# Three small moves in a two-block transformer kernel: residual scaling on GpSimd, two more warm-up products, constants later, output by pieces

## The edit

- `hidden_lo` scales tile k of the residual behind hidden chunk 6 + 2k (chunks 6, 8, ..., 20) in the last feed-forward, and no longer behind chunk k (0 to 7).
- The four loads of constants, all issued before the first hidden chunk so far, are issued behind chunks 8, 12 and 16 of the first feed-forward.
- TensorE does 10 products of zeros at the start, where it did 8.
- The output in memory is one contiguous array for token half 0, and one contiguous piece for each of the three stores of token half 1; the host puts the pieces together.

```diff
+X_FIRST = FC - 2 * KC          # FC = 22, KC = 8
...
+        def second_out(first, end):
+            return out[1].rearrange("p c -> (p c)")[first * P:end * P].rearrange("(p c) -> p c", p=P)
...
-            sp.dma_start(out[:, 0, :], out_tok[:, 0, :]).then_inc(stored, 16)
+            sp.dma_start(out[0], out_tok[:, 0, :]).then_inc(stored, 16)
             sp.wait_ge(out_ready, 2)
-            sp.dma_start(out[:, 1, 512:768], out_tok[:, 1, 512:768]).then_inc(stored, 16)
+            sp.dma_start(second_out(512, 768), out_tok[:, 1, 512:768]).then_inc(stored, 16)
             sp.wait_ge(out_ready, 3)
-            sp.dma_start(out[:, 1, 768:D], out_tok[:, 1, 768:D]).then_inc(stored, 16)
+            sp.dma_start(second_out(768, D), out_tok[:, 1, 768:D]).then_inc(stored, 16)
...
-            def hidden_lo(e, scale_x=False):
+            def hidden_lo(e, parts=range(FC), scale_x=False):
                 if scale_x:
                     pool.wait_ge(x_factor_made, 1)
-                for f in range(FC):
+                for f in parts:
                     pool.wait_ge(hid_hi_done, FC * e + f + 1)
...
-                    if scale_x and f < KC:
-                        nc.gpsimd.tensor_tensor(x[:, f, :], x[:, f, :], x_factor[:], ALU.mult).then_inc(x_scaled, 1)
+                    if scale_x and f >= X_FIRST and (f - X_FIRST) % 2 == 0:
+                        k = (f - X_FIRST) // 2
+                        nc.gpsimd.tensor_tensor(x[:, k, :], x[:, k, :], x_factor[:], ALU.mult).then_inc(x_scaled, 1)
             add_squares(0)
+            hidden_lo(0, range(0, 8))
             pool.dma_start(const[:, 0:NCONST], const_in).then_inc(const_loaded, 16)
+            hidden_lo(0, range(8, 12))
             pool.dma_start(rows[:], rows_in).then_inc(rows_loaded, 16)
             pool.dma_start(pool_w[:], pool_w_in).then_inc(pool_loaded, 16)
+            hidden_lo(0, range(12, 16))
             pool.dma_start(sgu_w[:], sgu_w_in).then_inc(sgu_loaded, 16)
-            hidden_lo(0)
+            hidden_lo(0, range(16, FC))
...
-                    act.dma_start(out[:, 1, 0:512], out_tok[:, 1, 0:512]).then_inc(stored, 16)
+                    act.dma_start(second_out(0, 512), out_tok[:, 1, 0:512]).then_inc(stored, 16)
...
-WARM = 8
+WARM = 10
```

More of the change, by code:

```diff
@@ L2066 @@
     args = [nc.dram_tensor(k, v.shape, F32, kind="ExternalInput").ap() for k, v in arrays.items()]
-    args.append(nc.dram_tensor("out", (P, TT, D), F32, kind="ExternalOutput").ap())
+    args.append(nc.dram_tensor("out", (TT, P, D), F32, kind="ExternalOutput").ap())
     build(nc, *args)
@@ L2070 @@
     y = r.results[0]["out"]
-    return y.transpose(1, 0, 2).reshape(1, S, D)
+    flat = y[1].reshape(-1)
+    second = [flat[a * P:b * P].reshape(P, b - a) for a, b in ((0, 512), (512, 768), (768, D))]
+    return np.concatenate([y[0], np.concatenate(second, 1)]).reshape(1, S, D)
```

## The computation

```
x = x + 0.5 * swiglu(rms_norm(x, g1), w_gate, w_up, w_down)        # block 1, feed-forward 0
x = x + concat(attention(x), pooled(x)) @ w_out                    # block 1, mixer
x = x + 0.5 * swiglu(rms_norm(x, g2), w_gate, w_up, w_down)        # block 1, feed-forward 1
x = x + 0.5 * swiglu_2(rmsnorm(x, g1), w_in, w_out)                # block 2, feed-forward 2
x = x + hybrid_mixer(rmsnorm(x, gm), ...)                          # block 2, mixer
x = x + 0.5 * swiglu_2(rmsnorm(x, g2), w_in, w_out)                # block 2, feed-forward 3, the last
return rmsnorm(x, final_norm)
def swiglu(x, g, u, d): return (silu(x @ g) * (x @ u)) @ d
```

## The kernel as it stood

| what | value |
|---|---|
| median of three runs | 1052.18 us (1052.0 to 1052.93) |
| the profiled execution's own time | 1055.91 us |
| its span in the profile | 1054.1 us |
| PE busy | 1046.1 us, 99% of the span |
| DVE, ACT, POOL busy | 777.8, 616.0, 190.9 us |
| mean granted TensorE clock | 0.998 |
| chain that ended last | PE 99% |

### One profiled run, no edit

One profiled execution on the slowest core, in us unless ns is written; L12 is line 12 of the kernel. 1 busy time (PEld: TensorE's weight loads), 2 busy tenths in 40 slices (PEclk: granted clock), 3 DMA queues, 4 the chain that ended last, 5 costly groups with the idle time before them and its releaser, 6 DMA issues.

```text
span 1054.1 us, 17418 instructions
## 1 busy us (share of the span) xinstructions
PE 1046.1 (99%) x6040; PEld 915.0 (87%) x6040; DVE 777.8 (74%) x1117; ACT 616.0 (58%) x947; POOL 190.9 (18%) x208
## 2 busy tenths in 40 slices
PE   9999999999999999999999999999999999999997
PEld 7888888888888888888888888888888888888886
DVE  6876667799896776678776667788987778866543
ACT  7756544466775554557556445755665566655542
POOL 2211130110211111101111100233311032311100
PEclk9999999999999999999999999999999999999999
DMA  7865565454365555565555564655465555655551
GB/s 278 305 196 193 188 197 185 163 189 147 114 215 195 195 198 184 181 210 188 197 197 187 180 207 150 226 181 191 161 219 195 198 169 198 218 190 187 177 189 73
DMA packets 56577, 200.51 MB, mean 190 GB/s; under 512 B 6416, under 2 KB 6672, under 8 KB 56400
## 3 DMA queue, kind: packets, MB, share of 16 engines
q1 hardware_dynamic: 55584, 196.37, 55.7%
q0 software_dynamic: 656, 3.18, 0.8%
q10 hardware_dynamic: 288, 0.31, 0.1%
HBM read 198.78 MB, written 1.05 MB: 190 GB/s over the span
## 4 chain that ended last, share of the span: by engine, by line
PE 99%; DMA 0%; DVE 0%; ACT 0%; issue 0%; DVEq 0%
PE pair L1546 54%; PE pair L1547 27%; PE pair L1540 5%; PE pair L1542 5%; PE pair L1541 5%; PE pair L1897 0%; PE pair L1812 0%; PE pair L1840 0%; DMA w_raw<-stream 0%; PE pair L1765 0%; PE pair L1603 0%; PE pair L1821 0%; PE pair L1798 0%; PE pair L1618 0%; PE pair L1774 0%; PE pair L1755 0%
## 5 line engine op out<-in xcount | busy, mean ns | idle before, releaser
L1546 PE MATMUL pair<-x_hl,w_hi 128*128 128x512 f32 x1792 | 615.8, 391 | 0.7 <-DVE x_hl L976 0.6
L970 DVE TENSOR_TENSOR w_lo<-w_raw,w_hi 128x1024 fp32r<-128x1024 f32 x367 | 459.1, 1255 | 204.7 <-ACT w_hi L540 204.4
L540 ACT ACTIVATE w_hi<-w_raw 128x1024 fp32r<-128x1024 f32 x367 | 383.8, 1055 | 232.7 <-PE pair L1547 183.6
L1547 PE MATMUL pair<-x_hl,w_lo 128*128 128x256 f32 x1792 | 496.6, 277 | 0.0
L1546 PEld LDWEIGHTS pair<-x_hl,w_hi 128*128 128x128 f32 x1792 | 337.2, 188 | 73.9 <-issue 2.1
L1547 PEld LDWEIGHTS pair<-x_hl,w_lo 128*128 128x128 f32 x1792 | 337.2, 188 | 0.1
L1546 PE MATMUL pair<-wide,w_hi 128*128 128x512 f32 x720 | 245.3, 389 | 0.0
L1547 PE MATMUL pair<-wide,w_lo 128*128 128x256 f32 x720 | 198.7, 276 | 0.0
L1546 PEld LDWEIGHTS pair<-wide,w_hi 128*128 128x128 f32 x720 | 135.1, 188 | 28.3
L440 POOL TENSOR_TENSOR wide<-side,wide 128x256 fp32r<-128x256 f32 x88 | 86.6, 984 | 378.0 <-ACT wide L624 378.0
L1547 PEld LDWEIGHTS pair<-wide,w_lo 128*128 128x128 f32 x720 | 135.1, 188 | 0.0
(11 more groups left out here) (206 smaller groups left out, 783.3 us busy)
## 6 DMA issues: line engine op xcount, KB each, us to landing
w_raw<-stream SPq DMA_DIRECT2D x363, 512.0 KB, 4.2
w_raw<-stream SPq DMA_DIRECT2D x16, 256.0 KB, 4.1
const<-const_in POOLq DMA_DIRECT2D x1, 1248.0 KB, 9.5
x<-x_in SPq DMA_DIRECT2D x4, 256.0 KB, 4.1
rows<-rows_in POOLq DMA_DIRECT2D x1, 576.0 KB, 11.5
sgu_w<-sgu_w_in POOLq DMA_DIRECT2D x1, 512.0 KB, 14.2
qk_a<-gain_in POOLq DMA_DIRECT2D x1, 512.0 KB, 3.9
out<-v_tok SPq DMA_DIRECT2D x1, 512.0 KB, 2.6
```

The costliest lines, as they stand in the source:

```text
L540: nc.scalar.activation(w_hi[:, slot, at:at + BW], w_raw[:, slot, :], ACT.Copy).then_inc(w_hi_done, 1)
L970: nc.vector.tensor_tensor(w_lo[:, slot, :], w_raw[:, slot, :], w_hi[:, slot, at:at + BW].bitcast(F32), ALU.subtract).then_inc(w_split, 1)
L1546: nc.tensor.matmul(dst, a_hi, b_hl.rearrange("p a s -> p (a s)"), start=first, stop=False, skip_group_check=True)
L1547: return nc.tensor.matmul(dst[:, 0:S], a_lo, b_hl[:, 0, :], start=False, stop=last, skip_group_check=True)
```

## Timing with the edit

The kernel needs nearly the same time, 0.21% more.

The changed kernel took 1055.63 us (median of 22 runs, 1053.89 to 1060.99), the kernel before 1053.12 us in the same comparison (22 runs, 1051.43 to 1057.16). The ratio is 1.0021 with a 95% interval of 1.0012 to 1.0030: slower by some 2.2 us. The forecast was 1052.0 us with a range of 1050.3 to 1052.8, so both the time and the direction were missed. The executions of the changed kernel fall in two groups: 6 of the 22 took 1053.89 to 1054.50 us at a mean granted clock of 0.999 to 1.000, the other 16 took 1055.19 us or more at 0.995 to 0.998.

What follows compares the result with a forecast made beforehand. TensorE was taken to bound the kernel, busy for 1046 of 1054.1 us. Head (0.2 us at best) and output (0.1 us) summed to 0.2 us less, for a forecast of 1052.0 us, range 1050.3 to 1052.8.

Steps and rivals of the forecast that it cites:

- The step that failed: Residual scaling and loads of constants: TensorE waits for neither, so moving them brings nothing by itself.
- The way to a slower time that was named: Scalings spread over chunks 6 to 20 bring a slow stretch on, for 1055 us; slower by over 0.2%: chance 0.04.
- Taking the stretch as a chance of the profiled execution: Last feed-forward: chunks of 5.60 us, not 5.44, some 3 us in all, taken as absent from the timed runs.
- the sum: Whole kernel: head and contiguous output together give 0.2 us less.
- The head: Start of the kernel: two more products of zeros fill a 0.6 us wait; 0.2 us gained at best, 0.3 lost at worst.
- The bound of 0.2 us: Head: TensorE needs block 5 at 21.0, VectorE has it split at 20.8; beyond this slack an earlier clock becomes a wait.
- The output: End of the kernel: the contiguous output moves the same bytes and was given 0.1 us.

## Afterwards

### Why the prediction was wrong

**The main cause.** The change made the kernel 2.2 us slower by the ratio. The loss comes from where GpSimd scales the last residual tile: behind hidden chunk 20 of 0 to 21. TensorE needs all scaled tiles for the 16 transposes that open the last down projection. GpSimd's low part of chunk 20 needs ScalarE's high part, and ScalarE takes that only behind its copy of chunk 21, which waits for TensorE's last hidden product. The chain that ended last shows this order in the changed kernel (start, us, what), behind TensorE's last hidden product, which ends at 981.55:

```profile
981.57 0.60 ACT side L624
982.17 0.31 ACT wide L632
...
982.55 0.72 POOL wide L445
```

So the last scaling can't start before TensorE has done the hidden phase, and TensorE needs it right then. TensorE waited 2.75 us, and with its clock at half afterwards these transposes took 3.10 us where they took 1.91. From the last pair of hidden products (the last hidden pair) to the second product of the down projection (the second down product) it went from 2.55 to 7.01 us. With the scaling alone moved the kernel took 1057.53 us against 1052.95; with the scaling merely one chunk earlier throughout (5, 7 to 19) the changed kernel took 1051.42 instead of 1055.63.

**The step that failed.** The prediction held that TensorE waits neither for the scaling of the residual nor for the constants, and that moving them brings nothing. That was read from the list of waits of the kernel before. The list tells which waits exist, not which ones a move makes. The step put the new place of the scaling at nothing without looking at when TensorE asks for it. TensorE has a wait on the scaled residual in the code, and before the change it was met long before it was asked for: the last scaling, behind chunk 7, ended at 916.94, 69 us before the transposes at 985.91. The price could have been had from the old trace. There, by the same chain, chunk 20's low part starts at 987.10 and takes 0.73 us, a scaling behind a chunk takes 0.73 to 0.93, so the last tile would be done at about 988.7; the transposes started at 985.91. The difference is 2.8 us, and the wait measured was 2.75.

**The way to a slower time that was named.** It was a slow stretch brought on by the spread scalings, with hidden chunks of 5.60 us in place of 5.44, for 1055 us. The time came close by luck, the mechanism did not occur: the chunks of the changed kernel take 5.44 us. Nor does the scaling's old place bring that stretch on; two kernels that kept it there (the rest of the change alone, and ten warm-up products alone) ran 5.44 us as well, and in the profiled execution of before the stretch went on to 986, 69 us after the last scaling. Taking the stretch as a chance of the profiled execution was right.

**The half clock after the wait.** It was not in the sum. With the idle time filled by products of zeros the kernel took 1054.20 us instead of 1055.63 and the transposes 1.97 us at a granted clock of 1.00, and the stretch from the last hidden pair to the second down product 5.43 us instead of 7.01. So the clock adds 1.4 to 1.6 us to a wait of 2.75. The Trainium skill, page "TensorE: Matmul & The Clock Gate", section "What's actually happening", says that the array's clock is either 1.2 or 2.4 GHz and that recent activity decides; the trace agrees, with a granted clock of 0.50 in the windows from 985 to 988 after an idle stretch, and 1.00 where that stretch was filled.

**The head: "0.2 us at best".** The prediction gave the two extra warm-up products at most 0.2 us, because VectorE would not have a weight block split in time for an earlier TensorE. The mechanism of the gain was right, the term was mis-sized. Ten warm-up products closed the gap ahead of the first real product, a product took 0.39 us from 6.03 us on and not from 9.40, and a GpSimd instruction of the second feed-forward, at 343.26 in the kernel before, came 1.54 us earlier (1.36 with the ten products alone). The bound of 0.2 us took VectorE's times of one execution as fixed. Those hung on a load: ScalarE waited 2.15 us for the first second half of a weight block, which it began at 11.06. In all six later traces, of kernels with eight and with ten products, it began at 9.4 to 10.0. With that load on time there was room for the earlier pace: in the kernel with the scaling alone moved, which has eight products, VectorE had the block in question split at 19.66 and TensorE came to it at 21.15. The wait that the bound feared did occur elsewhere: in two of the five traces with ten products TensorE waited 0.37 and 0.67 us, near 7 us, for VectorE's low part of an earlier block, and in the second of these the gain at that GpSimd instruction was only 0.69 us. In the Trainium skill the same page and section say that the point at which the clock rises varies between executions of one kernel. The times bear it out only in part. Timed beside each other, eight products gave 4 of 15 executions at 1051.4 to 1051.6 us and 7 at 1052.7 to 1053.5, and ten gave 9 of 11 at 1051.4 to 1052.2. That fits eight products with an early rise in some executions, and then the two extra products gain nothing in those; no trace of eight products with an early rise was taken, and the ratio of 0.9995 (0.9976 to 1.0014) leaves the gain unproven by time.

**The output, "0.1 us".** Small, as said: the 128 KB stores landed after 2.0 us where they took 2.3, the 256 KB store 2.1 for 2.3, and the stretch behind the last issue fell from 3.08 to 2.74 us. With everything but the scaling changed the kernel took 1051.20 us, 1.75 below the kernel before: the head and the output. Of the later constants the traces show no share: the GpSimd instruction stands at 341.90 with ten products alone and at 341.95 with all but the scaling; by time it was not separated.

**The sum.** By the two profiled executions, head -1.5, output -0.3, wait and half clock +4.5: +2.7 us. Measured by the medians +2.5, by the ratio +2.2.

### What to carry to other kernels

Before work is moved later on a helper engine, find in the trace when the bottleneck engine asks for its result, and when the instruction that it is moved behind starts and ends: "no wait on it today" only says that there was slack. At the end of a software-pipelined phase the helper's last pieces come after the bottleneck engine has gone on, so whatever the next phase needs at once has to be queued ahead of them. And a wait on TensorE costs more than its length when the clock falls behind it; here about half as much again.

### What the runs showed of the hardware

- An idle stretch of 2.75 us in a kernel that was otherwise busy was followed by a granted clock of 0.50 from about 985 to 988 (16 transposes in 3.10 and 3.50 us instead of 1.91). The fall came at about 984.9 in the changed kernel, after work was back at 984.28, and at about 985.3 in the kernel with the scaling alone moved, just before work was back at 985.50. So nearly all of it fell on the work behind the gap and not on the idle time.
- Twelve products of zeros in the idle stretch kept the granted clock at 1.00.
- At the start of the span the granted clock of the windows does not tell TensorE's pace. Eight products of zeros (128x512, bf16) took 3.59 us there and twelve of the same took 2.76 us at 982.20, so 0.45 against 0.23 us each, and the windows say 1.00 for both.
- There is a slower pace of another kind, which the granted clock does not show: pairs 0.35 us apart instead of 0.34, at a granted clock of 1.00, from 890 to 986 us of the profiled execution of before (chunks of 5.60 us), at 7.6 to 20.2 us of the kernel with the idle time filled, and at 12.9 to 17.5 us of the one with ten warm-up products alone. What brings it on stays open.
